# The end of a fused layer kernel: last expert sums used straight from PSUM, and the final norm's weights put on by a diagonal product

**Profiler page.** The page is one execution under the profiler, slowest core; times in us unless marked ns, Lnnn a source line. Parts: engine busy times, 40 slices in busy tenths (PEclk is TensorE's granted clock), DMA queues, the critical chain, the costliest instruction groups (busy, mean ns, idle before and its releaser), DMA issues.

```text
span 1520.5 us, 40844 instructions
## 1 busy us (share of the span) xinstructions
PE 1302.2 (86%) x16297; PEld 723.4 (48%) x16298; DVE 682.1 (45%) x1481; ACT 208.5 (14%) x470; POOL 198.3 (13%) x254
## 2 busy tenths in 40 slices
PE   6988989999998699979998896696759877869695
PEld 3455656466665454535554453343425434435352
DVE  2444657446555544434545343432414524325255
ACT  2134532311201300000000000000000000000002
POOL 2021410000101112011121111112111111110201
PEclk9999989999999899989999898998979989979897
DMA  9865991950293599699999999999999978996962
GB/s 335 282 217 164 372 402 66 377 179 1 86 369 133 218 390 419 269 427 411 426 424 423 429 429 428 428 428 428 428 427 429 429 336 371 425 429 253 428 274 117
DMA packets 66388, 505.85 MB, mean 333 GB/s; under 512 B 6592, under 2 KB 6712, under 8 KB 39492
## 3 DMA queue, kind: packets, MB, share of 16 engines
q1 hardware_dynamic: 58900, 482.30, 77.6%
q0 software_dynamic: 7440, 22.93, 4.6%
HBM read 500.09 MB, written 5.11 MB: 332 GB/s over the span
## 4 chain that ended last, share of the span: by engine, by line
PE 63%; DMA 14%; issue 7%; DVE 7%; POOL 3%; ACT 2%; SPq 2%; POOLq 1%; ACTq 0%; DVEq 0%
PE psum L575 59%; DMA ring<-in_w_gu 12%; POOL ring L2457 2%; PE psum L812 2%; ACT region L2045 1%; DVE region L1963 1%; DMA ring<-in_w_ada 1%; DVE region L1468 1%; DMA ring<-in_w_down 1%; SPq L2517 1%; DVE rstd L1685 1%; DVE region L1290 1%; PE psum L844 1%; POOL region L2435 0%; DVE region L1943 0%
## 5 line engine op out<-in xcount | busy, mean ns | idle before, releaser
L575 PE MATMUL psum<-ring,region 128*32 128x256 f32 (+3 forms) x11392 | 725.2, 390 | 136.7 <-DMA ring<-in_w_gu 130.3
L575 PEld LDWEIGHTS psum<-ring,region 128*32 128x32 f32 (+2 forms) x11392 | 389.6, 114 | 443.4 <-DMA ring<-in_w_gu 152.8
L575 PE MATMUL psum<-region 32*128 32x320 f32 (+10 forms) x2714 | 245.9, 421 | 9.1 <-DVE region L1943 1.6
L2457 POOL COPY ring<-region 128x1024 f32<-128x1024 f32 x124 | 123.9, 1043 | 863.6 <-PE psum L575 863.6
L1943 DVE TENSOR_TENSOR region<-region,psum 128x1280 f32<-128x1280 f32 x110 | 161.4, 1467 | 119.5 <-PE psum L575 119.5
L1826 DVE TENSOR_SCALAR region<-psum,region 128x320 f32<-128x320 f32 x55 | 30.3, 551 | 342.5 <-PE psum L575 342.5
L2045 ACT ACTIVATE region<-psum 128x256 f32<-128x256 f32 (+8 forms) x164 | 72.8, 449 | 735.7 <-PE psum L575 632.4
L575 PE MATMUL psum<-region,ring 128*128 128x320 f32 x576 | 162.2, 439 | 0.8 <-DVE region L1743 0.8
L575 PEld LDWEIGHTS psum<-region 128*32 128x32 f32 (+5 forms) x2714 | 99.1, 137 | 130.7 <-issue 84.9
L575 PEld LDWEIGHTS psum<-region,ring 128*128 128x128 f32 x576 | 109.2, 192 | 48.3 <-issue 5.9
L2325 ACT ACTIVATE region<-region 128x256 f32<-128x256 f32 x55 | 23.0, 417 | 334.0 <-DVE region L1963 334.0
(11 more groups left out here) (348 smaller groups left out, 768.1 us busy)
## 6 DMA issues: line engine op xcount, KB each, us to landing
ring<-in_w_gu SPq DMA_DIRECT2D x128, 2048.0 KB, 12.2
ring<-in_w_down SPq DMA_DIRECT2D x33, 2048.0 KB, 10.6
region<-in_w_down SPq DMA_DIRECT2D x31, 2048.0 KB, 9.7
ring<-in_w_in SPq DMA_DIRECT2D x11, 2048.0 KB, 18.4
ring<-in_cache_k SPq DMA_DIRECT2D x64, 256.0 KB, 4.2
ring<-in_cache_v POOLq DMA_DIRECT2D x64, 256.0 KB, 5.7
ring<-in_w_ada SPq DMA_DIRECT2D x8, 2048.0 KB, 12.6
ring<-in_w_ada SPq DMA_DIRECT2D x8, 1024.0 KB, 15.4
```

The lines of the kernel that those rows point to most:

```text
L575: return pe.matmul(out, lhsT, rhs, start=start, stop=stop, skip_group_check=True)
L2457: pool.tensor_copy(ring[:, moe_slot[n], part], landing[i][:, part])\
```

**Timings so far.**

| what | before |
|---|---|
| time, median of 3 | 1522.87 us |
| the profiled execution: its time, its span | 1522.12 us, 1520.5 us |
| PE busy, share of the span | 1302.2 us, 86% |
| DVE busy | 682.1 us, 45% |
| ACT busy | 208.5 us, 14% |
| mean granted TensorE clock | 0.935 |
| last expert: last weights landed | 1492.22 us |
| last down products begin | 1492.36 us |
| DVE addition of one 128x1280 combination, mean of 110 | 1467 ns |
| DVE copy of 128x512 out of PSUM, mean of 32 | 692 ns |
| fp32 product 128x128 by 128x320, two records each, 576 records | 162.2 us busy |

**Computes.**

```python
def moe(h, p):                      # xt: 320 rows, 4 of 32 experts each
    ...
    yb = lax.map(run, (tok_slot, w_slot, blk_exp))      # expert outputs, weighted
    out = jnp.zeros((N + 1, D), F32).at[tok_slot].add(yb.reshape(P, D))
    return out[:N]

x = x + gt2 * moe(h, p)             # gt2: one vector for the prompt, one for each sample

def rmsnorm(x, g):
    y = x * lax.rsqrt(jnp.mean(x * x, axis=-1, keepdims=True) + EPS)
    return y * g

y_prompt = rmsnorm(hp, g_final)
y_sample = rmsnorm(hs, g_final)
```

**Modification.** The last block is treated apart. Its down products start with the half that was landed apart, and the small product that spreads the slot weights comes between the halves. The second combination goes to banks 0 to 3, so it does not wait for the reading of the first. The first combination's sums are not added to `accT`: DVE adds gate times `accT` to `xT` ahead of them, and gate times the sums straight from PSUM after. The second combination is still added to `accT` first. ACT builds eight 128x128 diagonals with the final norm's weights; PE multiplies each `xT` tile by its diagonal where it transposed before. ACT squares `xT` by features, and PE sums the squares with products against a column of ones. DVE and ACT share the scaling of the six row tiles; POOL and the load of the weights as rows have no part in it any more.

```diff
@@ -265,7 +265,6 @@
         accT = E.take(KT, NT)
 
         fin_at = E.at
-        fin_sq = Area(fin_at).take(KT, NT)
         bias_f32 = Area(E.at + KT * NT).take(2 * FF)
         act_g = E.take(WIDE)
         act_s = E.take(WIDE)
@@ -307,14 +306,15 @@
         step_of = E.take(3)
         reached = E.take(3, NE)
         plan_row = E.take(N_LIST)
-        fin_ss = E.take(6)
         fin_rstd = E.take(3)
-        fin_gain = E.take(D)
+        gain_diag = E.take(KT, P)
         x1_sq = Area(REGION - KT * NT).take(KT, NT)
         landing = [region[:, REGION + KT * NT - UNIT:REGION + KT * NT]]
         assert E.at <= REGION - KT * NT
         pos = E.take(3, ROUNDS * NE)
         y_out = h2_tok
+        y_pairs = y_out.rearrange("p j (c r f) -> p j r c f", r=2, f=P)
+        fin_sq = Area(0).take(2, KT // 2, NT)
         top_ix = sb("top_ix", [P, 3, 8], U32)
         least_ix = sb("least_ix", [1, 8], U32)
 
@@ -444,14 +444,12 @@
         y_copied = sem("y_copied")
         combined = sem("combined")
         added = sem("added")
-        acc_final = sem("acc_final")
         x2_ready = sem("x2_ready")
         x2_squared = sem("x2_squared")
-        fin_ss_set = sem("fin_ss_set")
-        gain_in = sem("gain_in")
+        fin_rstd_set = sem("fin_rstd_set")
+        gain_set = sem("gain_set")
+        fin_inverse = sem("fin_inverse")
         y_stored = sem("y_stored")
-        y_scaled = sem("y_scaled")
-        y_gained = sem("y_gained")
 
 
         groups, used, turn = {}, [0] * 8, {}
@@ -1093,23 +1091,26 @@
                         last.then_inc(gate_full, 1)
                 last.then_inc(unit_read[c], 1)
 
+            def down_half(half, expert, first):
+                i = 4 + half
+                if i in LANDED_APART:
+                    pe.wait_ge(piece_moved[LANDED_APART.index(i)], PIECES * expert + PIECES)
+                else:
+                    pe.wait_ge(unit_landed[moe_slot[i]], 16 * expert + (landed_base[i] + 16))
+                u = ring[:, moe_slot[i], :].rearrange("p (r f) -> p r f", r=4)
+                for r in range(4):
+                    last = spread(B_Y, actT[:, 4 * half + r, :], lambda cols: u[:, r, cols],
+                                  first and r == 0, not first and r == 3)
+                last.then_inc(unit_read[i], 1)
+
             def down(expert):
-                for half in range(2):
-                    i = 4 + half
-                    if i in LANDED_APART:
-                        pe.wait_ge(piece_moved[LANDED_APART.index(i)], PIECES * expert + PIECES)
-                    else:
-                        pe.wait_ge(unit_landed[moe_slot[i]], 16 * expert + (landed_base[i] + 16))
-                    u = ring[:, moe_slot[i], :].rearrange("p (r f) -> p r f", r=4)
-                    for r in range(4):
-                        last = spread(B_Y, actT[:, 4 * half + r, :], lambda cols: u[:, r, cols],
-                                      half == 0 and r == 0, half == 1 and r == 3)
-                    last.then_inc(unit_read[i], 1)
-
-            def combine(r):
+                down_half(0, expert, True)
+                down_half(1, expert, False)
+
+            def combine(r, first_bank=B_SUM):
 
                 for c in range(GROUPS):
-                    last = mm(psum[:, B_SUM + c, 0:NT], y_rows[LANES[c], P * r:P * r + P],
+                    last = mm(psum[:, first_bank + c, 0:NT], y_rows[LANES[c], P * r:P * r + P],
                               selwT[LANES[c], :], True, True)
                 last.then_inc(combined, 1)
 
@@ -1225,26 +1226,39 @@
 
             blocks = later + 1
             pe.wait_ge(act_turned, blocks)
-            down(NE - 1)
+            down_half(1, NE - 1, True)
             pe.wait_ge(weight_hot_ready, blocks)
+            pe.wait_ge(added, 2 * blocks - 2)
             spread_weights()
+            down_half(0, NE - 1, False)
             pe.wait_ge(y_copied, blocks)
             pe.wait_ge(selw_ready, blocks)
+            combine(0)
+            pe.wait_ge(gate_clamped, blocks)
+            pe.wait_ge(up_clamped, blocks)
             pe.wait_ge(hgT_copied, blocks + 1)
+            combine(1, B_GATE)
+
+            pe.wait_ge(gain_set, 1)
             for r in range(2):
-                pe.wait_ge(added, 2 * blocks + (r - 2))
-                combine(r)
-            pe.wait_ge(acc_final, 1)
-
-
-
-            for half in range(2):
-                pe.wait_ge(x2_ready, half + 1)
-                for j, (t0, n) in enumerate(TILES):
-                    out = claim(pe, ALLB, "y", j, half)
-                    for i in range(4):
-                        last = pe.transpose(out[0:n, P * i:P * i + P], xT[:, 4 * half + i, t0:t0 + n], ident)
-                    last.then_inc(full_sem("y", j, half), 1)
+                pe.wait_ge(x2_ready, r + 1)
+                outs = [claim(pe, ((4, 5, 6), (0, 1, 2))[r], "y", j, r) for j in range(3)]
+                if r == 0:
+                    fin_ss = claim(pe, (7,), "fin_ss")
+                for c in range(KT // 2):
+                    if r:
+                        pe.wait_ge(x2_ready, c + 2)
+                    m = 2 * c + r
+                    for j, (t0, n) in enumerate(TILES):
+                        last = mm(outs[j][0:n, P * c:P * c + P], xT[:, m, t0:t0 + n], gain_diag[:, m, :], True, True)
+                        if c == KT // 2 - 1:
+                            last.then_inc(full_sem("y", j, r), 1)
+                for c in range(KT // 2):
+                    pe.wait_ge(x2_squared, 1 if r == 0 else 2 + c // 2)
+                    for j, (t0, n) in enumerate(TILES):
+                        last = mm(fin_ss[0:n, j:j + 1], fin_sq[:, r, c, t0:t0 + n], ones[:, 0:1],
+                                  (r, c, j) == (0, 0, 0), r == 1 and c == KT // 2 - 1)
+            last.then_inc(full_sem("fin_ss"), 1)
 
         own_count = {}
 
@@ -1997,46 +2011,53 @@
                              bass.ds(last_round, 1), False)
             hot_weights(bass.ds(dve.value_load(ints[0:1, AT_ORDER + NE - 1:AT_ORDER + NE], min_val=0,
                                                max_val=NE - 1), 1))
+            steps[0], steps[1] = 0, tail_step
+            gates = modT[:, 40:48, :].rearrange("p (c r) s -> p r c s", r=2)
+            x_pairs = xT[:].rearrange("p (c r) t -> p r c t", r=2)
+
+            def add_samples(r, src, part):
+
+                add = fin_add[:, 256 * part:256 * part + 256].rearrange("p (m b t) -> p m b t", m=4, b=NB)
+                step(dve.tensor_tensor(add, src[:, :, TP:NT].rearrange("p m (b t) -> p m b t", b=NB),
+                                       over(gates[:, r, :, 1:9], 3, TD), ALU.mult))
+                x_s = x_pairs[:, r, :, TP:NT]
+                step(dve.tensor_tensor(x_s, x_s, add.rearrange("p m b t -> p m (b t)"), ALU.add))
+
+            def add_prompt(r, src, c):
+
+                x_p = x_pairs[:, r, c, 0:TP]
+                return dve.scalar_tensor_tensor(x_p, src[:, c, 0:TP], gates[:, r, c, 0:1], x_p, ALU.mult, ALU.add)
+
+            dve.wait_ge(added, 2 * later)
+            for c in range(4):
+                last = add_prompt(0, acc_pairs[:, 0], c)
+            step(last)
             slot_weights(later, bass.ds(dve.value_load(ints[0:1, bass.ds(later + AT_ROUND, 1)], min_val=0,
                                                        max_val=ROUNDS - 1), 1))
-            steps[0], steps[1] = 0, tail_step
-            step(dve.memset(fin_ss, 1.0))
-            dve.tensor_copy(fin_ss[:, 0:1], fin_ss[:, 1:2]).then_inc(fin_ss_set, 1)
-            for r in range(2):
-                add_sums(later, r)
-            dve.wait_ge(added, 2 * later + 2)
-            dve.tensor_copy(plan_row[0:1, 0:1], plan_row[0:1, 1:2]).then_inc(acc_final, 1)
-            dve.wait_ge(*own(acc_final))
-
-            for half in range(2):
-                ms = slice(4 * half, 4 * half + 4)
-                gate = modT[:, 40 + 4 * half:44 + 4 * half, :]
-                at = slice(4 * half, 4 * half + 4)
-                add = fin_add[:, 256 * half:256 * half + 256].rearrange("p (m b t) -> p m b t", m=4, b=NB)
-                step(dve.tensor_tensor(add, accT[:, at, TP:NT].rearrange("p m (b t) -> p m b t", b=NB),
-                                       over(gate[:, :, 1:9], 3, TD), ALU.mult))
-                x_s = xT[:, ms, TP:NT]
-                dve.tensor_tensor(x_s, x_s, add.rearrange("p m b t -> p m (b t)"), ALU.add)
-                for i in range(4):
-                    m = 4 * half + i
-                    last = dve.scalar_tensor_tensor(xT[:, m, 0:TP], accT[:, m, 0:TP], gate[:, i, 0:1],
-                                                    xT[:, m, 0:TP], ALU.mult, ALU.add)
-                last.then_inc(x2_ready, 1)
-                dve.wait_ge(*own(x2_ready))
-
-            dve.wait_ge(x2_squared, 6)
-            fin = fin_ss.rearrange("p (j h) -> p j h", j=3)
-            step(dve.tensor_tensor(fin_rstd, fin[:, :, 0], fin[:, :, 1], ALU.add))
 ```

(89 more changed lines are left out.)

**After the run.** Change in run time: +0.89%.

The changed kernel is slower: 1541.43 us median of 10 runs against 1524.39 us for the kernel before, also 10 runs, ratio 1.0089 with a 95% interval of 1.0064 to 1.0115. (The ratio leaves out the one execution after the change that fell in a slower state, at 1552.79 us, and is not the quotient of the two medians, which is 1.011.) Single runs spread widely, 1518.46 to 1534.98 us before and 1529.31 to 1552.79 after. Within the profiled executions the tail can be compared without that spread. I call tail the time from the first of the last expert's down products to the end of the span: 1492.36 to 1520.5, 28.1 us, before, and 1493.56 to 1534.2, 40.6 us, after. It is 12.5 us longer, which is 0.8% of the kernel: that lies within the interval of the measured ratio, so the tail can account for the whole loss.

A forecast was written before the change was run, and what follows sets the result against it. Only the tail from 1492.36 us acts, each stage waiting for the one before, not bandwidth. PE ends near 1509.8, last store 1513.4 instead of 1516.66, 3.1 us saved: 1519.8 us, 8 in 10 between 1517.3 and 1522.7.

The forecast's parts named there:

- The earlier start: In the tail before PE's turning: first half of xT ready near 1500.4 us, where before the turning began at 1506.17.
- The shorter end: After PE ends near 1509.8 us: roots and reciprocal 0.9, three scalings of 0.7 on two engines, last store about 1513.4.
- The sums and the diagonal products: On PE in the final norm: 24 diagonal products 5.4 us against 4.89 for transposes, 24 one-column sums 4 us.
- The clock step: PE's clock around the turning more likely than not holds; if it falls and returns as before, about 2 us go.
- The case named as the worst: PE's clock falls and stays at half: 9.4 us of products take 18.8, kernel ends at about 1529 us.

**Why the prediction was wrong.**

I forecast 1519.8 us, a gain of 3.1 us, and the kernel became 0.89% slower. The main cause is the new final norm on TensorE: fp32 products by a diagonal and one-column sums, run one after the other with the clock at half. From the first turning to PE's last instruction it takes 24.2 us (1502.32 to 1526.48), where the transposes took 4.9. The tail, from the last expert's first down product to the end of the span, grew from 28.1 to 40.6 us. With the old norm put back behind the same new first part, it shrank to 24.5 us, and the kernel took 1525.66 us against 1528.35 before, a timed difference whose interval still includes zero. The balance of the tail, in the traces (rounded, so the last digits need not add up):

| stage | before | after | difference |
|---|---|---|---|
| last down products begin, to the first turning | 13.8 us | 8.8 us | -5.0 |
| PE: turning (and sums) | 4.9 us | 24.2 us | +19.3 |
| PE done, to the end of the span | 9.4 us | 7.7 us | -1.7 |
| sum | 28.1 us | 40.6 us | +12.5 |

- **The earlier start was right.** The forecast had the first half of `xT` ready at 1500.4, 8.0 us after the down products begin; it came 8.7 us after them. The second combination directly behind the first and the gating out of PSUM do what was expected. The first combination itself gained less: forecast 1.2 us earlier in the tail, it came 0.4 us earlier, since it still waited for the slot matrix.
- **The shorter end was right.** Root, reciprocal and the shared scaling were put at 3.6 us from PE's end to the last store; it was issued 3.2 us after (1526.48 to 1529.63). From there to the end of the span took 4.6 us in place of 3.8, which was not forecast and whose cause was not tested. (The forecast's own positions for that store, 1516.66 and 1513.4, give a gain of 3.3 us, not 3.1.)
- **The sums and the diagonal products were mis-sized.** The sums were put at 0.17 us each, 4 us in all, though the row they came from gives 0.25 (2.0 us for 16 records, two to a product); no reason was given for less. With the clock held at full by extra products in the gap before, 12 took 3.04 us: 0.25 each, 6.1 in all. A sum has one column of moving data, but it still loads a tile of 128 columns of weights twice (64 columns for the sample rows): in the profile after, the weight loader is busy 4.95 of the 5.04 us of a group of sums. The 24 diagonal products were put at 5.4 us and took 4.06 for 12 at full clock, 8.1 in all. Their price was scaled down by moving columns from products with 320 of them; in those the weight loads fill 109.2 of 162.2 us, in the 12 diagonal products 3.3 of 4.06, so the likely reason is that the loads do not shrink with the moving data. Together the two terms were 4.8 us too little. Even at full clock the stage would be 14.2 us, an estimate, and the kernel about 2.5 us slower than before, so these two terms alone turn the forecast gain into a loss.
- **The clock step failed, and it is the larger error.** The forecast thought it more likely than not that the clock would hold, because both combinations now fill part of the gap; and if not, that it would come back some 4 us into the turning, as it did before, at a price of 2 us. It fell at 1502.2 (PE was busy 1.36 of the 4.5 us before, with both combinations in them) and was never back in 24 us. With extra products filling that gap it did not fall there, so the gap brought it down. At half clock 12 products took 7.13 us and 12 sums 5.04. Twice (7.1 + 5.0) is 24.2 against 14.2: about 10.0 us for the clock.
- **Work on TensorE was taken for what brings the clock back.** The forecast let the clock return behind the new products as it had behind transposes. Before, it came back about 4.3 us after the first of the transposes. With transposes put back in the changed kernel (the norm's weights left out) and the sums kept, it was back just behind the first 12 transposes and fell again behind the first group of sums. With 18 of the 24 sums left out and the products kept, it came back only after 13.7 us. With PE kept busy in the gap, it still fell right behind 3 us of sums, and then 3.4 us of diagonal products did bring it back. So the kind of work matters. Transposes brought it back each time, also with the old norm put back, and no group of some 5 us of sums did. Diagonal products did it in two kernels, after 3.4 us in one, and failed twice in the changed kernel, for some 7.1 us each; the first of these groups had no sum before it. The sums therefore cannot be all that kept it down. What exactly the chip counts stays open. The Trainium skill, in the section "PE-mode transpose" of "TensorE: Matmul & The Clock Gate", states that the full clock does not engage for transposes. The traces disagree: in the kernel before, the granted clock went from 0.50 to 1.00 near 1510.4 with nothing but transposes on PE since 1506.17. These are its windows there (length, busy us of PE, PEld, DVE, ACT and POOL, the granted clock, DMA share, GB/s):

```profile
1509.00:1510.00 1.00, 1.00 (x6) 1.00 (x5) 0.00 (x0) 0.83 (x3) 0.00 (x0) 0.50 0.00 0
1510.00:1510.50 0.50, 0.50 (x5) 0.46 (x4) 0.00 (x0) 0.50 (x2) 0.00 (x0) 0.55 0.00 0
1510.50:1511.00 0.50, 0.50 (x5) 0.30 (x3) 0.00 (x0) 0.38 (x2) 0.00 (x0) 1.00 0.00 0
```

- **The case named as the worst was the one that came.** Clock at half to the end was given as the strongest way to slower, with 1529 us, and a small chance. Its mechanism is what the trace shows. The stage took 24.2 us where that case had 18.8: the products' true size makes most of what it missed.

**What to carry to other kernels.**

A step that moves work from an idle engine to TensorE is priced at the clock of that stretch and with its weight loads. Here each fp32 sum over 128 partitions cost two loads of its tile for one column of output (24 loads, 4.95 us, for 12 sums), and 12 diagonal products were 24 matmul records where 12 transposes are 12. In a tail where every engine waits for the one before, ask first which engine has time: here ScalarE squared the rows behind the transposes at about 0.8 us a tile and ended 1.1 us after the last transpose, while the sums that replaced this cost 10.1 us on the path. And take a change of several parts apart: the first part here shortened the tail by 3.6 us in its trace, the second lengthened it by 16.1.

**What was not expected of the hardware.**

- TensorE can show records back to back for 24 us (busy 7.08 of 7.10 us, 5.00 of 5.00, 7.00 of 7.00, 5.08 of 5.10) and be granted only 0.50 of its clock all through.
- The clock can fall with no idle time before it: in the kernel that kept PE busy in the gap before the turning it went from 1.00 to 0.50 at about 1517.6, behind 3.0 us of one-column sums.
- The halved clock does not double these groups: 12 diagonal products went from 4.06 to 7.13 us (1.76 times) and 12 sums from 3.04 to 5.04 (1.66 times), so part of their time does not seem to go by the granted clock.
